# Modulation tiles moved behind products 14 and 15 of each mixer, and one out of the last norm

### Which function is being tuned?

```python
for l in range(DEPTH):
    mod = (jax.nn.silu(c) @ p['w_ada'][l] + p['b_ada'][l])[:, None, :]
    shift1, scale1, gate1, shift2, scale2, gate2 = jnp.split(mod, 6, axis=-1)
    h = rmsnorm(x, p['g_mix'][l]) * (1 + scale1) + shift1
    mix, ... = token_mixers(h, ...)        # w_in: 8 column groups; mixer C: conv of 31 taps, LayerNorm
    x = x + gate1 * mix
    h = rmsnorm(x, p['g_ffn'][l]) * (1 + scale2) + shift2
    f = swiglu(h, ...) if l % 2 == 0 else moe_swiglu(h, ...)   # top 2 of 8 experts, by a router
    x = x + gate2 * f
```

### What does the change do?

Eight tiles of each mixer, two each behind products 7 to 10 (6 to 9 in the second layer), go behind products 14 and 15, four each. The second turn of a mixer goes from behind product 11 (10 in the second layer) to a new place behind the token mixing, `("mixed", l)`, and its bias on VectorE from behind the convolution to behind the pooling's scale. At the last norm three tiles run instead of four; the order of the tiles stays, so that two run among and three behind the transposes of the rows for the experts. Waits follow.

```diff
-for _key, _n in ([(("in", 0, q), 2) for q in range(3, 11)] + [(("mix", 0, 0), 4), (("mix", 0, 1), 2), (("mix", 0, 2), 2)]
+for _key, _n in ([(("in", 0, q), 2) for q in range(3, 7)] + [(("in", 0, 14), 4), (("in", 0, 15), 4)]
+                 + [(("mix", 0, 0), 4), (("mix", 0, 1), 2), (("mix", 0, 2), 2)]
                  + [(("norm", 1), 4)] + [(("ff", h, f), 2) for h, f in FF_FILLS]
-                 + [(("norm", 2), 4)] + [(("in", 1, q), 2) for q in range(4, 10)]
+                 + [(("norm", 2), 4)] + [(("in", 1, 4), 2), (("in", 1, 5), 2), (("in", 1, 14), 4), (("in", 1, 15), 4)]
                  + [(("mix", 1, 0), 4), (("mix", 1, 1), 2), (("mix", 1, 2), 2)]
-                 + [(("norm", 3), 4), (("route", 0), 2), (("route", 1), 2)]):
+                 + [(("norm", 3), 3), (("route", 0), 2), (("route", 1), 3)]):
-TURN = {("in", 0, 7): 0, ("in", 0, 11): 1, ("mix", 0): 2, ("ff", 0, 3): 3, ("ff", 0, 8): 4, ("ff", 1, 3): 5,
-        ("in", 1, 6): 6, ("in", 1, 10): 7, ("mix", 1): 8, ("route",): 9}
+TURN = {("in", 0, 7): 0, ("mixed", 0): 1, ("mix", 0): 2, ("ff", 0, 3): 3, ("ff", 0, 8): 4, ("ff", 1, 3): 5,
+        ("in", 1, 6): 6, ("mixed", 1): 7, ("mix", 1): 8, ("route",): 9}
...
                     ada_turn("in", l, q)
+                    if q == 14:
+                        pe.wait_ge(*step(l, "lnb_root", 1))
                     ada_fill("in", l, q)
                     if q == 11:
-                        pe.wait_ge(*ada_row_after(16 + 48 * l))
+                        pe.wait_ge(*ada_row_after(8 + 48 * l))
...
                         pe.wait_ge(*step(l, "lnc_in", 1))
-                        pe.wait_ge(*ada_out_after(1 + 6 * l))
+                        pe.wait_ge(*ada_out_after(6 * l))
                         channel_sum(3, [outs[:, 4 + ct, :] for ct in range(2)]).then_inc(s["lnc_sum"], 1)
...
                 pe.wait_ge(*step(l, "pooled", 1))
+                pe.wait_ge(*ada_row_after(16 + 48 * l))
...
                 pe.wait_ge(*step(l, "mix_read", 1))
+                ada_turn("mixed", l)
                 ada_fill("mix", l, 0)
...
+                    if i == 2:
+                        pe.wait_ge(*ada_out_after(1 + 6 * l))
... ScalarE
                 upper(u4 + 10)
-                ada_rows(("in", l, 10))
                 upper(u4 + 11)
...
                 for q in (14, 15):
                     evac(q, proj[:, HOME[A_B] + q - 14, :])
+                    ada_rows(("in", l, q))
... VectorE
-                ada_section("in", l, 11 - l)
...
                 dve.sem_inc(s["pool_free"], 1)
+                ada_section("mixed", l)
```

More of the change, by code:

```diff
@@ L345, in ada_turned @@
                 return PP[1][:, 1, P + m * P:P + m * P + SPAN]
-            q, at = {"in": (3, 0), "mix": (1, HT + P), "ff": (2 * (key[-1] % 2) + 1, HT + P)}[key[0]]
+            q, at = {"in": (3, 0), "mixed": (0, HT + P), "mix": (1, HT + P), "ff": (2 * (key[-1] % 2) + 1, HT + P)}[key[0]]
             return PP[q][:, m, at:at + SPAN]
```

### What did one profiled run look like?

The page is one execution under the profiler, slowest core; times in us unless marked ns, Lnnn a source line. Parts: engine busy times, 40 slices in busy tenths (PEclk is TensorE's granted clock), DMA queues, the critical chain, the costliest instruction groups (busy, mean ns, idle before and its releaser), DMA issues.

```text
span 1674.0 us, 26732 instructions
## 1 busy us (share of the span) xinstructions
PE 1548.1 (92%) x11956; PEld 1463.9 (87%) x11956; DVE 477.0 (28%) x804; ACT 371.9 (22%) x622; POOL 416.6 (25%) x224
## 2 busy tenths in 40 slices
PE   7699989999999999999998975999999998999992
PEld 4399879899999999998997954999999988999992
DVE  1457662500111011226986231011110110010115
ACT  2321252322221222223225221111111110010114
POOL 0358135332343334424923302000000000000005
PEclk9899999999999999999999997999999998999995
DMA  7646242554343332333534083879789793748644
GB/s 234 190 130 174 76 126 82 176 168 127 86 124 119 101 101 61 104 125 104 156 97 126 6 288 128 274 272 323 244 270 330 271 306 117 247 151 303 221 140 176
DMA packets 291576, 286.76 MB, mean 171 GB/s; under 512 B 8109, under 2 KB 283199, under 8 KB 291414
## 3 DMA queue, kind: packets, MB, share of 16 engines
q1 hardware_dynamic: 203286, 230.23, 41.8%
q10 hardware_dynamic: 84400, 42.51, 9.2%
q0 software_dynamic: 3760, 12.09, 1.9%
HBM read 266.45 MB, written 19.07 MB: 171 GB/s over the span
## 4 chain that ended last, share of the span: by engine, by line
PE 87%; DVE 5%; DMA 3%; SPq 2%; issue 2%; ACT 1%; POOL 1%; POOLq 0%; ACTq 0%; DVEq 0%
PE PP L783 36%; PE PP L1109 22%; PE PP L1121 11%; PE PP L824 7%; PE PP L796 3%; PE PP L757 2%; PE PP L768 1%; DMA adaw<-in_w_ada 1%; PE PP L1080 1%; PE PP L1091 1%; DVE mem L1584 1%; DVE mem_r L1578 1%; PE PP L957 1%; DMA mem<-in_w_ada 1%; SPq L508 1%
## 5 line engine op out<-in xcount | busy, mean ns | idle before, releaser
L783 PE MATMUL PP<-hT_r,mem_r 128*128 128x260 f32 x2624 | 435.4, 285 | 4.6 <-DVE xT L1596 3.2
L639 POOL TENSOR_TENSOR mem_r<-mem,mem_r 128x1024 fp32r<-128x1024 f32 (+1 forms) x108 | 317.8, 2959 | 471.6 <-ACT mem_r L1237 471.2
L1109 PE MATMUL PP<-big,mem 128*128 128x144 f32 (+2 forms) x2816 | 375.2, 296 | 13.2 <-issue 12.4
L1109 PEld LDWEIGHTS PP<-big,mem 128*128 128x128 f32 x2816 | 372.9, 192 | 14.1 <-issue 12.8
L783 PEld LDWEIGHTS PP<-hT_r,mem_r 128*128 128x128 f32 x2624 | 363.7, 188 | 11.6 <-issue 7.7
L783 PE MATMUL PP<-mem_r 128*128 128x260 f32 x1312 | 263.8, 283 | 0.0
L783 PEld LDWEIGHTS PP<-mem_r 128*128 128x128 f32 x1312 | 201.8, 188 | 0.0
L1121 PE MATMUL PP<-big,mem 128*128 128x144 f32 (+2 forms) x1408 | 193.5, 294 | 0.0
L1121 PEld LDWEIGHTS PP<-big,mem 128*128 128x128 f32 x1408 | 186.6, 190 | 0.0
L739 POOL DMA_INDIRECT mem<-y_by_expert,place x10 | 9.5, 949 | 617.2 <-SPq L586 614.4
L824 PE MATMUL PP<-adaw,cs 128*9 128x128 f32 x1280 | 148.3, 274 | 14.0 <-DMA adaw<-in_w_ada 9.1
(11 more groups left out here) (237 smaller groups left out, 1064.9 us busy)
## 6 DMA issues: line engine op xcount, KB each, us to landing
mem<-in_w_moe SPq DMA_DIRECT2D x48, 1536.0 KB, 8.7
mem<-in_w_moe SPq DMA_DIRECT2D x32, 1408.0 KB, 8.8
adaw<-in_w_ada ACTq DMA_DIRECT2D x80, 512.0 KB, 5.0
mem<-in_w_dense SPq DMA_DIRECT2D x20, 1024.0 KB, 5.4
mem<-in_w_in SPq DMA_DIRECT2D x16, 1024.0 KB, 5.6
mem<-in_w_moe SPq DMA_DIRECT2D x16, 1024.0 KB, 7.0
mem<-in_w_dense SPq DMA_DIRECT2D x16, 704.0 KB, 4.7
mem<-in_w_out SPq DMA_DIRECT2D x8, 1024.0 KB, 5.1
```

Source lines behind the costliest of these rows:

```text
L639: pool.tensor_tensor(r_(raw), raw, read_(hi), ALU.subtract).then_inc(w_lo, 1)
L783: mm = pe.matmul(PP[q][:, h, 0:HT], r_(w[:, k, :]), r_(x[:, k, HT * h:HT * h + HT]), start=(i == 0 and w is wh and x is hi), stop=(i == le ...
L1109: mm = pe.matmul(PP[w][:, f % 2, 0:n], raw[:, w, k, :], hn[:, k, 0:n], start=(k == 0), stop=(k == KD - 1))
```

### How long did it take before?

| what | value |
|---|---|
| median of 3 runs | 1675.71 us (1673.39 to 1676.51) |
| profiled execution, own time | 1675.75 us |
| its span in the trace | 1674.0 us |
| TensorE matmul busy | 1548.1 us (92%) |
| VectorE, ScalarE, GpSimd busy | 477.0, 371.9, 416.6 us |
| mean granted TensorE clock | 0.971 |
| chain that ended last | TensorE 87%, VectorE 5%, DMA 3% |
| modulation fills (L824) on TensorE | 1280 matmuls, 148.3 us |

### Faster or slower?

The edit cost 0.96% of the run time.

The changed kernel took 1691.55 us (median of 4 runs, 1688.07 to 1694.65) against 1675.73 us: 1.0096 times the kernel before, 95% interval 1.0071 to 1.0121. That is 15.8 us slower, where 5.8 us were forecast. The profiled execution spans 1690.8 us.

A forecast was written before the change was run, and what follows sets the result against it. TensorE was taken to set the pace where the change acts, with the convolution already the limit in the second mixer. Terms: +2 + 11.5 - 8 = +5.5 us, forecast 1681.5 us, range 1675.0 to 1688.0.

The forecast's parts named there:

- Second mixer: Input projection and convolution of the second mixer: convolution already the limit, moved tiles come back later, about 11.5 us lost.
- the 14.4 us come back behind it: Second mixer: the eight moved tiles' 14.4 us of TensorE return after the channel sum, about 11.5 us lost.
- some 10 us: Second mixer: TensorE would stand idle for some 10 us before the sum over the convolution's channels.
- First mixer: First mixer: sum starts 12 to 17 us earlier, tiles and two short waits come back: 2 us lost, give or take 3.
- VectorE's wait of 17.28 us: First mixer, after the taps: VectorE's 17.28 us idle for the transpose behind product 11 goes.
- estimate of 5 us for GpSimd: First mixer: GpSimd runs units 13, 14 and 15 without gaps against the last seven taps, estimated at 5 us.
- two short waits for a fourth tile: First mixer: two short waits for a fourth tile come back later along with the tiles' 14.4 us; no separate size given.
- Last norm: Last norm: without the fourth tile, which waited for weights and held back ScalarE, the router ends about 8 us earlier.
- The strongest other way: First mixer's taps end at 161 us, second's 5 us earlier, norm gives 9 us: about 1670 us; chance of faster 0.10.

### Why was the prediction wrong?

It was right that the change slows the kernel, and in the main mechanism; it was wrong in size: 1681.5 us with a range up to 1688.0 was forecast, 1691.55 us measured. (Its terms add up to +5.5 us, which is 1681.2 us; the 0.3 us change nothing.) Most of the miss is one term, the second mixer's.

**The main cause, as forecast in kind.** The eight modulation tiles of each mixer, 14.4 us of TensorE, used to stand where TensorE would otherwise have waited for VectorE's 31-tap convolution. Moved behind products 14 and 15 of the input projection, they left 6.7 us (first mixer) and 9.9 us (second) of idle time ahead of the sum over the convolution's channels, and were then done behind it, on the path that sets the time. Two runs show it from both sides: with four of the eight tiles put ahead of the sum the kernel came to 1.0022 times the kernel before, and with four of the 31 taps left out of the changed kernel to 1.0004, against 1.0096 for the change. The same taps left out of the kernel before moved nothing (0.9998, 0.9978 to 1.0019).

**Second mixer, forecast +11.5 us, measured +18.8 (with this mixer's move alone the kernel was 1.07% slower).** The step that failed is "the 14.4 us come back behind it: about 11.5 us lost". It had the sum start 2.9 us earlier than before (14.4 less 11.5), the tiles come back as 14.4 us, and it put the wait for a fourth tile and a lower clock in this mixer at nothing. Counted from the mixer's first product, the sum began only 1.0 us earlier than before (96.9 against 97.9 us): the last 14 taps, with GpSimd at work beside all of them, took 30.50 instead of 26.27 us, and VectorE's tail behind them gave back a part (2.1 instead of 4.8 us). The sum then ran at the lower clock, 3.62 instead of 1.92 us, so that product 12 began 0.7 us later than before (100.6 against 99.9 us). And the tiles came back as 19.6 us (7.5 and 12.1), not 14.4: 4.0 us of waits for the fourth tile's weights and 1.0 us of low clock behind the longer wait are in it. Some 1.5 us were given back further on. The ring holds three tiles, so the fourth's load starts only when the first has been multiplied; with the fourth tile's waits taken away, in both mixers, the kernel was 7.5 us faster than the changed one (0.45%, give or take 0.32%). The forecast of "some 10 us" idle before the sum (measured 9.9) came out in part by chance: TensorE reached the sum 10.9 us earlier than before and not 14.4, as it had waited 2.6 us for GpSimd and then run at a lower clock (0.57 from 826 to 830 us), neither of which was forecast.

**First mixer, forecast 2 us lost, give or take 3, measured +5.0.** VectorE's wait of 17.28 us for TensorE's transpose of a modulation section did vanish. But the estimate of 5 us for GpSimd working through without its gaps was too small: the 14 taps ended at 169.0 instead of 161.1 us, 7.9 us later. The convolution's tail behind them took 2.1 us and not 4, so the sum began 11.5 us earlier than before, where 12 to 17 were forecast; it again ran at low clock, 3.68 us. The "two short waits for a fourth tile" were 0.4 and 2.1 us. As the same mixer differed by some 2 us between executions, the +5.0 is less sure than the second mixer's figure.

**Last norm, forecast 8 us gained, measured 7.6.** Right, and shown alone: with only that part the kernel was 0.40% faster (0.11 to 0.69%). With the fourth tile out of ScalarE's way, its last six activations of the norm followed one another, and the late tile's wait fell beside the scatter of the rows.

**The strongest other way** that the forecast named, about 1670 us, asked for taps that end at the old time, or earlier. They ended 4 to 8 us later. In the traces GpSimd splits the weights of the later products without the gaps that it had before (3.5 us in the first mixer, 3.2 us in the second, each a wait for ScalarE), against the same taps.

What stays open: of GpSimd's share no run was made; that its work makes the taps longer is read from the traces alone, where most of the last 14 taps beside it took 1.5 to 2.9 us each, and a tap while it stood idle 0.74 us. That TensorE's earlier products are what let GpSimd go on without gaps was not tested.

### What carries over to other kernels?

Filler work (independent work put where an engine would otherwise wait) is worth the wait that it covers: before moving it, ask which engine would be waited for at the old place, and how far ahead that engine is, not only where the new place has idle time. Filler that goes to an idle stretch further on must not leave a new one behind; of the two new places tried here, the one right in front of the wait was the better (1.0022 against 1.0096), and the old places did better still in the second mixer (162.6 against 172.2 us). A burst longer than the ring of its loads can bring a load's latency onto the path (here some 7.5 us), and a part of a change that gains by itself (here the last norm) is kept apart from one that loses.

### What did the hardware show that was not expected?

While VectorE ran its taps back to back (0.71 us each: 46 in 32.68 us), one subtraction of GpSimd over two SBUF inputs, usually 2.4 us, was recorded with 22.0 us: it ran beside some thirty taps and ended at 826.7 us, 2.2 us after the last of them, when VectorE had added a bias. In the first mixer one was recorded with 25.7 us and ended 2.3 us after the last tap of the streak, while VectorE waited. GpSimd after, in the timeline of the second mixer:

```profile
795.13 2.98 POOL L640 TENSOR_TENSOR mem_r<-mem,mem_r 128x1024 fp32r<-128x1024 f32 x1 [3.51 <-ACT mem_r L1244]
804.69 24.80 POOL L640 TENSOR_TENSOR mem_r<-mem,mem_r 128x1024 fp32r<-128x1024 f32 x2 [6.58 <-ACT mem_r L1244]
829.46 2.38 POOL L683 TENSOR_TENSOR big<-big 128x1052 f32<-128x1052 f32 x1
```

It was not so each time: the subtraction in the first row, in the same streak, took 2.98 us, and one tap beside it 2.85 us. What decides between the two isn't shown. From the bias on the two took turns, and a tap took 2.2 us on average (30.50 us for 14). The product whose weights the subtraction prepares waited 2.6 us for it after (before, the tiles covered that too). The Trainium skill, in "SBUF — State Buffer", section "SBUF: two separate sides", calls the pair of ports that VectorE and GpSimd share an exclusive lock, held for a whole instruction, with the other side blocked. The trace agrees that one side keeps the other out, with the 2.85 us of a tap that took 0.74 us alone; the 22.0 us show that in a streak this can last over some thirty instructions.

An idle stretch of 6.7 to 9.9 us also cost TensorE's clock behind it: 0.50 from 171 to 174 us, and 1.7 us for one channel sum. The same sum behind a wait of 2.7 us went either way: 2.02 us in the kernel before, and 3.46 us in the run with only the last norm changed:

```profile
183.90 3.46 PE L757 MATMUL PP<-work,ones 128*128 128x260 f32 x8 [2.72 <-DVE work L1651]
```

The Trainium skill, in "TensorE: Matmul & The Clock Gate", section "What's actually happening", describes a gate that halves the clock of an idle array; the two levels are those of the rows.
